# The result store of each expert tile moves from ScalarE's DMA queue to GpSimd's, and VectorE takes two weight splits earlier

## The chip, the cores and the metric

The kernel runs on one core of a Trainium2 chip. The metric is the device time of one execution in microseconds. Before the change three runs gave a median of 1417.94 us (1413.96 to 1418.27). TensorE is called PE, VectorE DVE, ScalarE ACT, GpSimd POOL and SyncE SP. "ACTq" or "POOLq" in a row is the sequencer of that engine, which runs register work and issues DMAs in the order of the engine's program.

## The reference, cut to what matters

One layer of a streaming encoder is computed for 1024 prompt tokens and 32 sample tokens, in float32. What the change touches is the mixture of experts: each token takes two of 16 SwiGLU experts.

```
for e in range(N_EXPERTS):
    hid = jax.nn.silu(xt @ W_gate_e[e]) * (xt @ W_up_e[e])
    y = y + combine[:, e:e + 1] * (hid @ W_down_e[e])
```

The inner size is 1024, the hidden size 512, so an expert's three matrices are 6.3 MB.

## The kernel before

The program is a row of phases with barriers between them: conditioning, the mixers, output projection with the router, experts (`phase_experts`), and a last phase that combines two expert rows per token (`phase_combine`). The change lies in `phase_experts`.

The router sorts the tokens by expert, and each expert's list is worked off in tiles of 128 tokens. Every engine runs the same two nested loops at run time: over the experts x, and over the tiles of an expert. Their bounds are read from a small table `plan` in SBUF with `value_load` (lines 1547 and 1548). All tiles but the last of an expert run in an inner loop, the last one behind it. Here there are 24 tiles for 16 experts: eight experts have one tile and eight have two. t counts tiles.

A tile on PE (lines 1730 to 1776): 48 matmuls of 512 columns for gate and up (two halves of 24), with the transposes of the first half's hidden rows inside the second half (`turn_h(0)`, line 1741). Then `turn_x(t)` (line 1728): eight transposes of `x_rows`, the rows of the tile that comes next. Then 24 matmuls of the down product into `ps_y`, with `turn_h(1)` among them. A float32 product is made of three: high by high, high by low, low by high parts.

ACT makes the high parts of the weights (`split`, line 1612, in six pairs of chunks), the silu, the high parts of the transposed rows and hidden values, and copies `ps_y` to the SBUF tile `y` (line 1651). Behind the last pair it issues the store of `y` to the scratch tensor in HBM (line 1655). In the last tile of an expert ACT and DVE split the next expert's weights, pair by pair: a splitting tile. In another tile they don't. DVE makes the low parts (line 1670), waits for ACT's silu and multiplies it with the up half (`product`, line 1691), and makes the low parts of hidden values and rows.

SP loads the weights: pair p of the next expert once the low part of pair p is made. POOL gathers the rows of the tokens. There is one buffer `x_rows`, so POOL in its tile t waits until `turn_x(t - 1)` has read it (`xt_done` at least t + 1), copies a column of the list to `index` (line 1582) and issues an indirect DMA (line 1586), whose rows `turn_x(t)` reads. Beside this POOL does nothing in the phase. The order on each engine is the order of the code, and no engine passes a wait in it.

Of the kernel before, what the change touches and what calls it, by code (L numbers as in the profile page):

```python
# [27 lines left out]
P = 128  # L28
# [25 lines left out]
SLOTS = 2 * NTOK  # L54
# [7 lines left out]
PRIMED = 4  # L62
# [69 lines left out]
def carry(e, idle):  # L132

    e.sem_inc(idle, 1)


def f32(ap):
    return ap.bitcast(F32)
# [1362 lines left out]
def phase_experts(nc, s):  # L1501
# [8 lines left out]
    with ExitStack() as ctx:  # L1510
# [16 lines left out]
        y = sb("y", [P, D])  # L1527
# [11 lines left out]
        y_done, y_stored, idle = sem("y_done"), sem("y_stored"), sem("idle")  # L1539
        block = ctx.enter_context(nc.Block())  # L1540
        a = s.args
        ident = s.const("ident")
# [15 lines left out]
        @block.sync  # L1558
        def _(sp):
            sp.dma_start(lists[:, 0:NE * NT], s.list_scr.rearrange("(p n) o -> p (n o)", p=P)).then_inc(lists_in, 16)  # L1560

            for n in range(RAW // 2):
                sp.sem_inc(raw_in[n], 64)
            for c in range(RAW, CH):
                load_chunk(sp, s, 0, c, raw[c], raw_in[c // 2])
            with sp.Fori(1, NE) as x:
                for c in range(CH):
                    if c % 2 == 0:
                        sp.wait_ge(lo_done, sp.snap(x * PAIRS + (c // 2 + 1 - PAIRS)))
                        carry(sp, idle)  # L1570
                    load_chunk(sp, s, sp.snap(x * 1), c, raw[c], raw_in[c // 2])

        @block.gpsimd
        def _(pool):

            for semaphore in (y_done, hid_done, hlo_done):
                pool.sem_inc(semaphore, PRIMED)
            pool.memset(lists[:, NE * NT:], 0)
            pool.wait_ge(lists_in, 16)

            def gather(column, n):
                pool.tensor_copy(index[:, :], lists[:, column]).then_inc(index_done, 1)  # L1582
                pool.wait_ge(index_done, n)
                if not isinstance(n, int):
                    carry(pool, idle)
                pool.indirect_dma_start(out=x_rows[:, :], out_offset=None, in_=s.h_scr[:, :],
                                        in_offset=bass.IndirectOffsetOnAxis(ap=index[:, 0:1], axis=0))\
                    .then_inc(x_in, 16)

            gather(slice(0, 1), 1)  # L1590

            def tile(x, t, j, last, last_expert):
                after = (x + 1) * NT if last else x * NT + j + 1
                column = slice(after, after + 1) if last_expert and last else bass.ds(pool.snap(after), 1)
                pool.wait_ge(xt_done, pool.snap(t + 1))
                carry(pool, idle)
                gather(column, pool.snap(t + 2))

            experts(pool, tile)
            total = pool.value_load(s.plan[0:1, 64 + NE - 1:64 + NE], min_val=0, max_val=32)  # L1600
            extra = pool.value_load(s.plan[0:1, 32 + NE - 1:32 + NE], min_val=0, max_val=8)
            pool.wait_ge(y_stored, pool.snap((total + extra + 2) * 16))
            carry(pool, idle)

        @block.scalar
        def _(act):
            def split(x, p, t):

                act.wait_ge(raw_in[p], act.snap(x * 64 + 64) if t is not None else 64)
                if t is not None:  # L1610
                    act.wait_ge(used, act.snap(t * CH + (2 * p + 2)))
                act.activation(w_hi[:, 2 * p:2 * p + 2], raw_pair[p], ACT.Copy).then_inc(hi_done, 1)  # L1612

            def x_high(t):

                act.wait_ge(xt_done, t + 2 if isinstance(t, int) else act.snap(t + 2))
                for n in range(2):
                    act.activation(x_hi[:, 4 * n:4 * n + 4, :], ps_x[n][:, :, :], ACT.Copy).then_inc(xhi_done, 1)

            def tile(x, t, j, last, last_expert):  # L1620
                splits = last and not last_expert
                after = act.snap(x + 1) if splits else None
                t2 = act.snap(t * 2)

                def pair(p):
                    if splits:
                        split(after, p, t)

                def silu(n):
                    act.wait_ge(used, act.snap(t * CH + 4 * (n + 1)))  # L1630
                    act.activation(act_g[:, n, :], ps_g[n][:, 0:256], ACT.Silu).then_inc(silu_done, 1)  # L1631

                def h_high(n):
                    act.wait_ge(ht_done, act.snap(t2 + (n + 1)))
                    act.activation(h_hi[:, 2 * n:2 * n + 2, :], ps_h[n][:, 0:2, :], ACT.Copy).then_inc(hhi_done, 1)

                pair(0)
                silu(0)
                pair(1)
                h_high(0)  # L1640
                pair(2)
                silu(1)
                x_high(t)
                h_high(1)
                pair(3)
                pair(4)
                start = act.value_load(s.plan[0:1, bass.ds(x, 1)], min_val=0, max_val=SLOTS)
                row = act.snap(start + j * P, min_val=0, max_val=SLOTS)
                act.wait_ge(used, act.snap(t * CH + CH))
                act.wait_ge(y_stored, act.snap(t * 16 + 16))  # L1650
                act.activation(y[:, :], ps_y.rearrange("p m n -> p (m n)"), ACT.Copy).then_inc(y_done, 1)
                pair(5)
                act.wait_ge(y_done, act.snap(t + (1 + PRIMED)))
                carry(act, idle)
                act.dma_start(s.y_scr[bass.ds(row, P), :], y[:, :]).then_inc(y_stored, 16)

            act.preload_act_table_set("silu_and_others")
            act.dma_start(s.y_scr[SLOTS:SLOTS + P, 0:P], ident).then_inc(y_stored, 16)
            for p in range(3):
                split(0, p, None)  # L1660
            x_high(-1)
            for p in range(3, PAIRS):
                split(0, p, None)
            experts(act, tile)

        @block.vector
        def _(dve):
            def split(x, p, first):
                dve.wait_ge(hi_done, p + 1 if first else dve.snap(x * PAIRS + (p + 1)))
                dve.tensor_tensor(w_lo[:, 2 * p:2 * p + 2], raw_pair[p], f32(w_hi[:, 2 * p:2 * p + 2]),  # L1670
                                  ALU.subtract).then_inc(lo_done, 1)

            def x_low(t):
                for n in range(2):
                    dve.wait_ge(xhi_done, 2 * t + n + 3 if isinstance(t, int) else dve.snap(t * 2 + (n + 3)))
                    last = dve.tensor_tensor(x_lo[:, 4 * n:4 * n + 4, :], ps_x[n][:, :, :],  # L1676
                                             f32(x_hi[:, 4 * n:4 * n + 4, :]), ALU.subtract)
                last.then_inc(xlo_done, 1)

            def tile(x, t, j, last, last_expert):  # L1680
                splits = last and not last_expert
                after = dve.snap(x + 1) if splits else None
                t2 = dve.snap(t * 2)

                def pair(p):
                    if splits:
                        split(after, p, False)

                def product(n):
                    dve.wait_ge(silu_done, dve.snap(t2 + (n + 1)))  # L1690
                    dve.tensor_tensor(hid[:, 256 * n:256 * n + 256], act_g[:, n, :], ps_g[n][:, 256:512],  # L1691
                                      ALU.mult).then_inc(hid_done, 1)

                def h_low(n):
                    dve.wait_ge(hhi_done, dve.snap(t2 + (n + 1)))
                    dve.tensor_tensor(h_lo[:, 2 * n:2 * n + 2, :], ps_h[n][:, 0:2, :],  # L1696
                                      f32(h_hi[:, 2 * n:2 * n + 2, :]), ALU.subtract).then_inc(hlo_done, 1)

                product(0)
                pair(0)  # L1700
                h_low(0)
                pair(1)
                product(1)
                pair(2)
                h_low(1)
                x_low(t)
                pair(3)
                pair(4)
                pair(5)

            for p in range(3):
                split(0, p, True)
            x_low(-1)
            for p in range(3, PAIRS):
                split(0, p, True)
            experts(dve, tile)

        @block.tensor
# [215 lines left out]
```

## Time and profile before

| | |
|---|---|
| median of three runs | 1417.94 us |
| the profiled execution | 1418.27 us |
| its span from first to last instruction | 1416.5 us |
| the experts phase on PE, first to last matmul | 916.6 to about 1350.2 us |
| PE busy in the span | 1147.4 us (81%) |
| DVE, ACT, POOL busy in the span | 840.7, 643.7, 216.3 us |
| PE busy between 916.5 and 1353.0 | 429.97 of 436.50 us |

A single profiled execution is behind all rows, and it is the slowest of the three by 0.33 us against the median. The chain that ended last covers only the last phase, so the experts phase is read from the waits, the stretches of time and the instructions in order of time. Lines with L and a number are lines of the kernel before. Busy matmuls overlap in the records: one of 512 columns is shown with 0.39 us while they start every 0.23 us.

### The profile page before, as it was taken

How to read it: one execution, taken by the hardware profiler on the slowest of the kernel's cores; microseconds unless marked ns; L12 is line 12 of the kernel's file. 1: busy time of each engine (PE TensorE's matmuls, PEld its weight loads, DVE VectorE, ACT ScalarE, POOL GpSimd, SP SyncE). 2: the span in 40 equal slices, each digit the busy share in tenths (PEclk: the TensorE clock that was granted, in tenths of full speed). 3: DMA queues.
4: the chain of work that ended last, by engine and by line, in shares of the span. 5: the costliest groups of instructions: out<-in, count | busy, mean ns of one | idle time of the engine just before them, and what ended most of it. 6: DMA issues, size and time to landing. Idle time of an engine off the chain costs nothing. (4 is left out here: it accounts for less than half of the span.)

```text
span 1416.5 us, 24603 instructions
## 1 busy us (share of the span) xinstructions
PE 1147.4 (81%) x8079; PEld 957.2 (68%) x8080; DVE 840.7 (59%) x1669; ACT 643.7 (45%) x1154; POOL 216.3 (15%) x282
## 2 busy tenths in 40 slices
PE   4199887988799887988848997299999999999910
PEld 3198666967588675977536875188778888888800
DVE  3715872378613884268744676668865575756349
ACT  4424553445433553345442221357755565656324
POOL 0201220012200330023200011211101111111032
PEclk9699998999889998999969998599999999999965
DMA  8422221232012221223044341598997677976155
GB/s 333 129 72 56 72 72 47 68 94 72 19 52 82 68 72 51 63 78 117 13 146 127 101 123 56 187 362 280 372 367 270 237 240 268 365 252 238 60 206 208
DMA packets 202841, 215.79 MB, mean 152 GB/s; under 512 B 15640, under 2 KB 167952, under 8 KB 202480
## 3 DMA queue, kind: packets, MB, share of 16 engines
q1 hardware_dynamic: 180400, 174.89, 38.6%
q0 software_dynamic: 6576, 21.77, 4.3%
q10 hardware_dynamic: 15792, 18.06, 3.6%
q8 instruction: 57, 0.93, 0.3%
q14 instruction: 16, 0.13, 0.0%
HBM read 187.89 MB, written 26.79 MB: 152 GB/s over the span
## 5 line engine op out<-in xcount | busy, mean ns | idle before, releaser
L710 PE MATMUL mixers_ps_proj<-early_h_hi,mixers_w_hi 128*128 128x352 f32 x384 | 130.5, 340 | 37.2 <-POOL mixers_a_hg L486 27.6
L1755 PE MATMUL experts_ps_g<-experts_w_hi,experts_x_hi 128*128 128x512 f32 x384 | 152.9, 398 | 2.2 <-DVE experts_x_lo L1676 2.2
L1757 PE MATMUL experts_ps_g<-experts_w_hi,experts_x_lo 128*128 128x512 f32 x384 | 150.6, 392 | 0.0
L1756 PE MATMUL experts_ps_g<-experts_w_lo,experts_x_hi 128*128 128x512 f32 x384 | 150.2, 391 | 0.0
L736 PE MATMUL mixers_ps_proj<-mixers_w_hi,early_h_hi 128*128 128x512 f32 (+1 forms) x288 | 127.2, 442 | 9.9 <-DVE mixers_w_lo L864 9.9
L499 POOL TENSOR_TENSOR mixers_k_lv<-mixers_decay,mixers_hk 128x1024 f32<-128x1024 f32 (+2 forms) x40 | 79.3, 1987 | 342.6 <-ACT mixers_decay L575 342.6
L711 PE MATMUL mixers_ps_proj<-early_h_lo,mixers_w_hi 128*128 128x352 f32 x384 | 128.4, 334 | 0.0
L712 PE MATMUL mixers_ps_proj<-early_h_hi,mixers_w_lo 128*128 128x352 f32 x384 | 128.2, 334 | 0.0
L737 PE MATMUL mixers_ps_proj<-mixers_w_lo,early_h_hi 128*128 128x512 f32 (+1 forms) x288 | 120.6, 419 | 0.0
L738 PE MATMUL mixers_ps_proj<-mixers_w_hi,early_h_lo 128*128 128x512 f32 (+1 forms) x288 | 119.4, 415 | 0.0
L1670 DVE TENSOR_TENSOR experts_w_lo<-experts_raw_more,experts_w_hi 128x2048 fp32r<-128x2048 f32 x48 | 108.5, 2289 | 9.0 <-ACT experts_w_hi L1612 7.6
L1670 DVE TENSOR_TENSOR experts_w_lo<-all_raw,experts_w_hi 128x2048 fp32r<-128x2048 f32 x48 | 109.6, 2287 | 6.7 <-ACT experts_w_hi L1612 6.7
L1612 ACT ACTIVATE experts_w_hi<-all_raw 128x2048 fp32r<-128x2048 f32 x48 | 91.8, 1915 | 28.0 <-PE experts_ps_g L1757 16.7
L710 PEld LDWEIGHTS mixers_ps_proj<-early_h_hi,mixers_w_hi 128*128 128x128 f32 x384 | 76.7, 200 | 39.7 <-POOL mixers_a_hg L486 27.7
L864 DVE TENSOR_TENSOR mixers_w_lo<-all_raw,mixers_w_hi 128x1024 fp32r<-128x1024 f32 x32 | 43.4, 1368 | 93.5 <-ACT mixers_w_hi L533 93.5
L1612 ACT ACTIVATE experts_w_hi<-experts_raw_more 128x2048 fp32r<-128x2048 f32 x48 | 90.1, 1910 | 1.0 <-DMA experts_raw_more<-in_W_down_e_dram 0.7
L1755 PEld LDWEIGHTS experts_ps_g<-experts_w_hi,experts_x_hi 128*128 128x128 f32 x384 | 72.6, 189 | 16.9 <-issue 2.6
L1757 PEld LDWEIGHTS experts_ps_g<-experts_w_hi,experts_x_lo 128*128 128x128 f32 x384 | 72.5, 189 | 15.7
L1756 PEld LDWEIGHTS experts_ps_g<-experts_w_lo,experts_x_hi 128*128 128x128 f32 x384 | 72.8, 189 | 14.5
L1582 POOL COPY experts_index<-experts_lists 128x1 int32 (+1 forms) x25 | 27.5, 1100 | 353.3 <-PE experts_ps_x L1728 351.7
L1771 PE MATMUL experts_ps_y<-experts_w_hi,experts_h_hi 128*128 128x512 f32 x192 | 79.6, 415 | 2.0 <-DVE experts_h_lo L1696 2.0
L1691 DVE TENSOR_TENSOR experts_hid<-experts_act_g,experts_ps_g 128x256 f32<-128x256 f32 x48 | 20.2, 421 | 101.5 <-ACT experts_act_g L1631 100.2
(267 smaller groups left out, 2615.0 us busy)
## 6 DMA issues: line engine op xcount, KB each, us to landing
experts_raw_more<-in_W_down_e_dram SPq DMA_DIRECT2D x128, 256.0 KB
all_raw<-in_W_gate_e_dram SPq DMA_DIRECT2D x96, 256.0 KB, 7.0
all_raw<-in_W_up_e_dram SPq DMA_DIRECT2D x96, 256.0 KB, 7.5
all_raw<-in_W_in_dram SPq DMA_DIRECT2D x32, 512.0 KB, 5.4
all_raw<-in_W_ada_dram SPq DMA_DIRECT2D x32, 512.0 KB, 5.3
y_scratch<-experts_y ACTq DMA_DIRECT2D x24, 512.0 KB, 6.2
condition_w_ada_in<-in_W_ada_dram SPq DMA_DIRECT2D x4, 2048.0 KB, 11.0
experts_raw_more<-in_W_gate_e_dram SPq DMA_DIRECT2D x32, 256.0 KB
```

The source lines that it names most:

```text
L710: pe.matmul(out, whi, xhi, start=(k == 0), stop=False)
L711: pe.matmul(out, whi, xlo, start=False, stop=False)
L712: last = pe.matmul(out, wlo, xhi, start=False, stop=(k == KD - 1))
L736: pe.matmul(out, xhi, whi, start=(k == 0), stop=False)
L737: pe.matmul(out, xhi, wlo, start=False, stop=False)
L738: last = pe.matmul(out, xlo, whi, start=False, stop=(k == KD - 1))
L1612: act.activation(w_hi[:, 2 * p:2 * p + 2], raw_pair[p], ACT.Copy).then_inc(hi_done, 1)
L1670: dve.tensor_tensor(w_lo[:, 2 * p:2 * p + 2], raw_pair[p], f32(w_hi[:, 2 * p:2 * p + 2]), ALU.subtract).then_inc(lo_done, 1)
L1755: pe.matmul(out, x_hi[:, k, :], w_hi[:, c, at], start=(k == 0), stop=False)
L1756: pe.matmul(out, x_hi[:, k, :], w_lo[:, c, at], start=False, stop=False)
L1757: ins = pe.matmul(out, x_lo[:, k, :], w_hi[:, c, at], start=False, stop=(k == KD - 1))
L1771: pe.matmul(ps_y[:, m, :], h_hi[:, f, :], w_hi[:, 8 + f, at], start=(f == 0), stop=False)
```

## The change

Three edits. The store of `y` leaves ACT's program and stands in POOL's tile, behind the gather, with the wait for the previous store, the wait for ACT's copy of this tile (`y_done`) and the reading of `plan` that its address needs. The one store of the identity ahead of the loops, which primes the count of stores, moves along. On DVE `pair(0)` stands ahead of `product(0)` and `pair(1)` ahead of `h_low(0)`.

```diff
@@ POOL
             gather(slice(0, 1), 1)
 
+            pool.dma_start(s.y_scr[SLOTS:SLOTS + P, 0:P], ident).then_inc(y_stored, 16)
+
             def tile(x, t, j, last, last_expert):
+                start = pool.value_load(s.plan[0:1, bass.ds(x, 1)], min_val=0, max_val=SLOTS)
+                row = pool.snap(start + j * P, min_val=0, max_val=SLOTS)
+
                 after = (x + 1) * NT if last else x * NT + j + 1
                 column = slice(after, after + 1) if last_expert and last else bass.ds(pool.snap(after), 1)
                 pool.wait_ge(xt_done, pool.snap(t + 1))
                 carry(pool, idle)
                 gather(column, pool.snap(t + 2))
+                pool.wait_ge(y_stored, pool.snap(t * 16 + 16))
+                pool.wait_ge(y_done, pool.snap(t + (1 + PRIMED)))
+                carry(pool, idle)
+                pool.dma_start(s.y_scr[bass.ds(row, P), :], y[:, :]).then_inc(y_stored, 16)
@@ ACT
                 h_high(1)
                 pair(3)
                 pair(4)
-                start = act.value_load(s.plan[0:1, bass.ds(x, 1)], min_val=0, max_val=SLOTS)
-                row = act.snap(start + j * P, min_val=0, max_val=SLOTS)
                 act.wait_ge(used, act.snap(t * CH + CH))
                 act.wait_ge(y_stored, act.snap(t * 16 + 16))
                 act.activation(y[:, :], ps_y.rearrange("p m n -> p (m n)"), ACT.Copy).then_inc(y_done, 1)
                 pair(5)
-                act.wait_ge(y_done, act.snap(t + (1 + PRIMED)))
-                carry(act, idle)
-                act.dma_start(s.y_scr[bass.ds(row, P), :], y[:, :]).then_inc(y_stored, 16)
 
             act.preload_act_table_set("silu_and_others")
-            act.dma_start(s.y_scr[SLOTS:SLOTS + P, 0:P], ident).then_inc(y_stored, 16)
@@ DVE
+                pair(0)
                 product(0)
-                pair(0)
+                pair(1)
                 h_low(0)
-                pair(1)
                 product(1)
                 pair(2)
                 h_low(1)
```

POOL's program before, at the end of one expert's last tile and the head of the next expert's loop (L1586 is the gather, L1554 the end of the loop over experts, L1547 and L1548 the reads of `plan`):

```order
L1582 ISA [waits experts_xt_done]
L1582 COPY experts_index<-experts_lists 128x1
L1583 REGISTER_ALU
L1586 DMA experts_x_rows<-h_scratch,experts_index 128x1024 [waits experts_index_done]
L1554 REGISTER_ALU
L1554 COMPARE_AND_BRANCH
L1547 TENSOR_LOAD all_plan
L1547 ISA x2
L1548 TENSOR_LOAD all_plan
```

The same place in the changed program, where L1606 is the store:

```order
L1586 DMA experts_x_rows<-h_scratch,experts_index 128x1024 [waits experts_index_done]
L1603 ISA
L1604 REGISTER_ALU [waits experts_y_stored]
L1606 ISA [waits experts_y_done]
L1606 DMA y_scratch<-experts_y 128x1024
L1554 REGISTER_ALU
L1554 COMPARE_AND_BRANCH
L1547 TENSOR_LOAD all_plan
L1547 ISA x2
L1548 TENSOR_LOAD all_plan
```

Between the gather of one tile and the wait for `xt_done` of the next there now stand the wait for ACT's copy and the store.

DVE's program at the start of a splitting tile, before (L1670 the low part of a pair, L1691 `product`, L1696 `h_low`):

```order
L1690 ISA
L1691 TENSOR_TENSOR experts_hid<-experts_act_g,experts_ps_g 128x256
L1669 ISA
L1670 TENSOR_TENSOR experts_w_lo<-all_raw,experts_w_hi 128x2048
L1696 TENSOR_TENSOR experts_h_lo<-experts_ps_h,experts_h_hi 128x256
```

and in the changed program, with line numbers three higher:

```order
L1672 ISA
L1673 TENSOR_TENSOR experts_w_lo<-all_raw,experts_w_hi 128x2048
L1693 ISA
L1694 TENSOR_TENSOR experts_hid<-experts_act_g,experts_ps_g 128x256
L1672 REGISTER_ALU
L1673 TENSOR_TENSOR experts_w_lo<-all_raw,experts_w_hi 128x2048
L1699 TENSOR_TENSOR experts_h_lo<-experts_ps_h,experts_h_hi 128x256
```

A split of 2048 columns now stands ahead of `product` and another ahead of `h_low`.

## Rows read from the trace of the kernel before

**Rows 1.** Stretches: us, busy time of each engine, PE's granted clock, DMA share, GB/s.
```profile
916.50:1353.00 436.50, 429.97 (x2016) 353.44 (x2016) 274.84 (x237) 256.03 (x261) 51.18 (x47) 0.99 0.79 272
1010.00:1050.00 40.00, 36.59 (x170) 29.16 (x170) 32.59 (x25) 29.11 (x27) 4.01 (x4) 1.00 1.07 370
```

**Rows 2.** Waits of PE and POOL, 917 to 1353: total us, times, longest.
```profile
PE experts_ps_h L1741 <- DVE experts_hid L1691: 1.7, 2, 0.9
...
POOL experts_index L1582 <- PE experts_ps_x L1728: 343.2, 23, 17.2
```

**Rows 3.** ACT in order of time, 972 to 977: start us, us, what, [idle before].
```profile
972.30 1.03 ACT L1651 ACTIVATE experts_y<-experts_ps_y 128x1024 f32<-128x1024 f32 x1 [0.23 <-PE experts_ps_y L1773]
973.22 1.91 ACT L1612 ACTIVATE experts_w_hi<-experts_raw_more 128x2048 fp32r<-128x2048 f32 x1
973.64 0.34 ACTq L1655 DMA_DIRECT2D y_scratch<-experts_y  x1
976.55 1.92 ACT L1612 ACTIVATE experts_w_hi<-all_raw 128x2048 fp32r<-128x2048 f32 x1 [1.42 <-PE experts_ps_g L1757]
```

**Rows 4.** PE in order of time: `turn_h(0)` and `turn_x` of one tile.
```profile
980.18 0.38 PE L1741 MATMUL experts_ps_h<-all_consts_sb,experts_hid 128*128 128x128 f32 x2
...
983.15 1.03 PE L1728 MATMUL experts_ps_x<-all_consts_sb,experts_x_rows 128*128 128x128 f32 x8
```

**Rows 5.** POOL in order of time: the index copy of two tiles.
```profile
948.96 0.18 POOL L1582 COPY experts_index<-experts_lists 128x1 int32 x1 [14.02 <-PE experts_ps_x L1728]
...
966.70 1.98 POOL L1582 COPY experts_index<-experts_lists 128x1 int32 x1 [15.80 <-PE experts_ps_x L1728]
```

**Rows 6.** POOL's sequencer between two experts, lines 1554 and 1548.
```profile
L1554 POOLq ALU_OP  x1: 32/32/32, 969.3 to 969.3; - x1
...
L1548 POOLq SEQ_ASSERT  x1: 18/18/18, 970.7 to 970.7; - x1
```

**Rows 7.** ACT's read of the plan for the store address (min/median/max ns).
```profile
L1647 ACTq TENSOR_LOAD <-all_plan x24: 272/278/293, 934.0 to 1346.2; - x24
```

**Rows 8.** DVE in order of time: the low part of pair 5.
```profile
975.16 2.29 DVE L1670 TENSOR_TENSOR experts_w_lo<-experts_raw_more,experts_w_hi 128x2048 fp32r<-128x2048 f32 x1 [0.37 <-ACT experts_w_hi L1612]
```

**Rows 9.** Gathers of the phase, line 1586, and their landing; then the stores, line 1655.
```profile
L1586 POOL DMA_INDIRECT experts_x_rows<-h_scratch,experts_index x25: 967/972/2507, 905.1 to 1328.0; - x25
...
DMA to landing us min/median/max: 4.3/7.1/8.1
L1655 ACTq DMA_DIRECT2D y_scratch<-experts_y x24: 338/338/403, 938.2 to 1351.8; - x24
...
DMA to landing us min/median/max: 2.7/6.2/6.8
```

**Rows 10.** The gather of 2507 ns beside DVE's work, then its own landing.
```profile
1309.00 2.29 DVE L1670 TENSOR_TENSOR experts_w_lo<-all_raw,experts_w_hi 128x2048 fp32r<-128x2048 f32 x1
1309.63 2.51 POOL L1586 DMA_INDIRECT experts_x_rows<-h_scratch,experts_index  x1 [0.79 <-POOL experts_index L1582]
DMA to landing us min/median/max: 5.8/5.8/5.8
```

**Rows 11.** PE behind a gap of 3.22 us, and the granted clock just after.
```profile
404.18 0.43 PE L710 MATMUL mixers_ps_proj<-early_h_hi,mixers_w_hi 128*128 128x352 f32 x1 [3.22 <-ACT mixers_hk L559]
405.60:408.60 3.00, 3.00 (x12) 3.00 (x12) 0.00 (x0) 0.00 (x0) 0.00 (x0) 0.50 0.00 0
```

**Rows 12.** Two other gaps of PE, in mixers and experts.
```profile
224.49 0.56 PE L832 MATMUL mixers_ps_ot<-all_consts_sb,mixers_normed 128*128 128x128 f32 x2 [2.86 <-ACT mixers_normed L616]
224.90:228.20 3.30, 2.56 (x11) 1.46 (x10) 2.40 (x6) 0.64 (x1) 0.00 (x0) 0.50 0.23 65
1022.00 0.44 PE L1741 MATMUL experts_ps_h<-all_consts_sb,experts_hid 128*128 128x128 f32 x2 [0.90 <-DVE experts_hid L1691]
```

**Rows 13.** The phase's end: the last store, the next phase's first gather.
```profile
1351.79 0.34 ACTq L1655 DMA_DIRECT2D y_scratch<-experts_y  x1
...
1357.61 0.94 POOL L1820 DMA_INDIRECT combine_y<-y_scratch,all_slot  x1 [28.68 <-PEq L1782]
```

## The prediction

> **What bounds the kernel now.** I read the stretches first. Over the experts phase PE is busy 429.97 of 436.50 us at a granted clock of 0.99, its full level of 2.4 GHz; DVE has 275, ACT 256, POOL 51 us [rows 1]. PE sets the pace, and all that the edits can give back is 6.5 us. Of that 3.4 us lie between 1010 and 1050, where the DMA share is 1.07 at 370 GB/s: several experts of one tile in a row ask for weights faster than they come. Then the waits: PE's are short (the longest 0.9 us), and POOL waits 343 us for PE's row transposes, 23 times [rows 2]. Its idle time looks free to take. So I followed a tile in order of time, to see what POOL's next instruction is for.
>
> **The clock of a tile.** All offsets count from the start Y of ACT's copy of `ps_y`, 972.30 in the tile shown [rows 3]. A period is 17.74 us (966.70 less 948.96, [rows 5]). In the next tile `turn_h(0)` starts at 980.18 = Y + 7.9 and `turn_x` at 983.15 = Y + 10.85 [rows 4]; from there to the next Y it is 17.75 - 10.85 = 6.9 us. `turn_x(t)` reads rows that POOL's tile t gathers. Before, that gather is issued as soon as `turn_x(t - 1)` is done, some 7 us ahead of Y, so it lands around Y with 10 us to spare.
>
> **The store on POOL, the main term.** POOL's tile t - 1 now ends with a wait for ACT's copy of tile t - 1. Queued behind it on POOL are the store, the loop's head, the index copy and the gather that `turn_x(t)` waits for. So this gather can't start before Y + 1.03 (the copy's length, [rows 3]), where it was free 7 us ahead of Y. Step by step, behind a splitting tile:
> - The store is issued about Y + 1.35, as on ACT (973.64 - 972.30, [rows 3]). Its descriptors on POOL are not in the trace. The nearest rows are 0.34 us on ACT's queue, 0.97 us for a gather on POOL and 2.5 us for a gather beside DVE's work [rows 9, 10]. I take 0.97.
> - The end of the loop and its head on POOL's sequencer run from 969.3 to 970.7, about 1.45 us [rows 6], and the reading of the store's row, 0.28 us and its register work on ACT, some 0.5 us [rows 7]. They run beside the descriptors, so the index copy is ready at about Y + 1.2 + 1.45 + 0.5 = Y + 3.2.
> - At that time DVE makes the low part of pair 5, from 975.16 to 977.45, Y + 2.86 to 5.15 [rows 8]. The index copy takes 0.18 us alone and 1.98 us beside such a split [rows 5]: I let it end with the split, at Y + 5.2, whatever the store's descriptors cost up to 3.8 us.
> - The gather follows 0.79 us later [rows 10], at Y + 5.95, and lands 7.1 us after its issue (4.3 to 8.1, [rows 9]). The weights of the next expert are under way then, so I take the median: Y + 13.05.
> - `turn_x` wanted it at Y + 10.85. PE stalls 13.05 - 10.85 = 2.2 us.
>
> There are 23 steps from a tile to the next. In 15 the earlier tile splits, in 8 it is the first tile of an expert with two. Behind those 8 no split stands on DVE, the loop is the short one and the transfers are idle: Y + 1.35 + 0.97 + 0.3 + 0.18 + 0.79 = Y + 3.6, and with 4.3 us Y + 7.9, with 7.1 us Y + 10.7. No stall by either. Of the 15, 8 lead to a tile without splits: 2.2 us each, 17.6. The other 7 lead to a splitting tile. There DVE's pair 0 now starts as soon as ACT has made its high part, by Y + 5.2 to 6.2, and can hold the gather itself: one gather beside a split took 2.51 us in place of 0.97, 1.54 more, though it landed 5.8 us after its issue [rows 10]. I take half of the 1.54: 3.0 us each, 21.0. The bounds for a stall are 5.95 + 5.8 - 10.85 = 0.9 and 5.95 + 1.54 + 8.1 - 10.85 = 4.7.
>
> The Trainium skill (SBUF — State Buffer, Who interferes with whom) says that a `tensor_tensor` with both inputs in SBUF contends only with a GpSimd instruction that reads SBUF, and infers that descriptor generation isn't held by it. The index copy's 1.98 us agrees; the gather's 2.51 us [rows 10] doesn't agree with the inference, perhaps since a gather reads its index. By the inference the 7 stalls would be 2.2 us too, 5.6 us less in the sum.
>
> **The clock of PE.** A gap of 3.22 us was followed by a stretch at 0.50, and one of 2.86 us as well; one of 0.90 us wasn't, the stretch around it has 1.00 [rows 1, 11, 12]. 0.50 is 1.2 GHz. The half-clock stretch measured is 3.0 to 3.3 us long at least, in which half the work is done: 1.65 us lost, and between `turn_x` and the next Y it lies on PE's path. Gaps of 2.2 to 3.0 us lie near the 2.86: I take three stalls in four, 15 x 0.75 x 1.65 = 18.6 us; bounds none and 25.
>
> **What is given back.** With periods longer by 2 us or more the weights have time, so the 3.4 us lost between 1010 and 1050 go: -3.4.
>
> **The two moved splits on DVE.** In a tile that splits behind one that doesn't, ACT has pair 0 early and DVE is idle, so the split fits in front of `product(0)`. Where both split, ACT's pair 0 ends at 976.55 + 1.92 = 978.47 [rows 3]; a split of 2.29 us [rows 8] and a product of some 0.4 bring `product(0)` to 981.2, 1.0 us past 980.18 [rows 4]. But PE then stalls at `turn_x` in the same tile for rows that don't depend on it, and the 1.0 goes into that wait. Cost nothing here; if the gather were in time it would be up to 7 x 1.0 = 7 us, less what ACT gains by not issuing the store (0.34 us and its waits, about 0.6 from the end of the copy). The other side: the weights of pairs 0 and 1 are asked for somewhat earlier, worth at most the 3.4 counted above.
>
> **ACT without the store.** Its sequencer has 0.6 us less behind pair 5 and 0.5 us less ahead of the copy. ACT is 256 of 436 us busy and PE waits for it in no row: nothing. The identity store at the phase's start moves beside ACT's table load and behind POOL's first gather: nothing waits for it for 30 us.
>
> **The end.** The last store is issued at 1351.79 and lands 2.7 us later, and the barrier follows [rows 9, 13]. On POOL the idle transfers give 4.3 for a gather, 1.6 more; a store of known rows may cost as little as 0. I take 1.2. The Trainium skill (DMA: Bandwidth & Descriptors, Latency and other measured facts) gives about 1 us to the first byte by software descriptors and 0.6 by hardware. By that it would be 0.4, and the sum 0.8 less.
>
> **The sum.** 17.6 + 21.0 + 18.6 - 3.4 + 1.2 = 55.0 us. On the profiled execution, 1416.5 us of span and 1418.27 in all, that is 1473.3; this execution lies 0.3 above the median, so 1473 us against it, 3.9% slower.
>
> **The rivals.**
> 1. The gather is late but PE's clock stays up: 55.0 - 18.6 = 36.4, 1454 us. For it: the gaps are shorter than those with a drop shown, and PE is denser here. Against it: 2.2 to 3.0 is far nearer to 2.86 than to 0.90. Chance 0.27.
> 2. The gather is later than I say: it shares POOL's one queue with the store just ahead and lands 8.1 us after issue, and DVE's pair 0 holds it each time: 8 x 3.25 + 7 x 4.7 = 59, with 25 for the clock and the rest as above 81, so 1499 us. Chance 0.17.
> 3. The gather lands in time, because the index copy slips in ahead of pair 5's split and the transfer takes 4.3 us: Y + 3.2 + 0.2 + 0.8 + 4.3 = 8.5. Then only the late `product(0)` is left, 7 x (1.0 - 0.6) - 3.4 + 1.2 = about +1: 1419 us, no change. Against it: 3.2 lies inside the split, not ahead of it, and the transfers are busy. Chance 0.03.
> 4. The other side: as 3, but the earlier requests for weights and the freed ACT win back what the DMA-bound stretch lost while `product(0)` is in time, -3.4 to -6.5: 1412 us. It decides at a landing before Y + 10.85 in all 15 steps. Chance 0.03.
>
> The forecast itself has 0.50. A change of 0.3% (4.3 us) is about what a measurement tells from none. Slower by more: 0.50 + 0.27 + 0.17 = 0.94; same 0.03; faster 0.03. The range reaches to rival 1 with a smaller stall (15 x 1.2 without a clock drop and the rest is 16 us; I stop at 1438, which leaves out a tenth) and up to rival 2: 1438 to 1500.
>
> **What would show it.** Right: PE's waits name the row gather at the row transposes, 15 times, 2 to 3 us, none behind the 8 tiles without splits; the store stands in POOL's rows about 1.35 us behind ACT's copy and the index copy ends with the split of pair 5; the period behind a splitting tile is 20 to 22.5 us and 17.75 behind the others; short stretches at 0.50 appear within the phase; the stretch with full DMA share is gone. Wrong: gathers issued ahead of Y + 5, or landing before `turn_x`; stalls at `turn_h(0)` that are larger than those at `turn_x`; a clock of 1.00 throughout. What would break the forecast most is the landing time, of which one microsecond moves the sum by 15.

## The result

| | before | changed |
|---|---|---|
| median | 1418.11 us (4 runs, 1413.96 to 1420.4) | 1491.88 us (4 runs, 1484.89 to 1498.19) |
| ratio | | 1.0522 (95% interval 1.0469 to 1.0576) |
| the profiled execution | 1418.27 us | 1478.94 us |
| its span, mean granted clock | 1416.5 us, 0.905 | 1477.3 us, 0.899 |

The change costs 74 us. I predicted 55 more, 1473 us in a range of 1438 to 1500. The direction and the main wait are right and the time lies inside the range, but it lies nearer to rival 2 (1499) than to the forecast. Each experiment below stands beside runs of the kernel before from its own batch. The ratios are estimates over all the runs and not quotients of the two medians; the two differ by up to 0.3%. The profiled execution of the changed kernel is the fastest of five, 61 us above its counterpart; a second profile, taken with the last experiments, has a span of 1483.8 us.

### The profile page after: what moved, and what is told of

Its sections match the earlier page's. It is cut to its first block and busy times, and to the rows that moved or that the text cites. A ratio compares the mean times of both kernels' runs of the same rounds, so it can differ in the third digit from the quotient of the medians.

```text
span 1477.3 us, 24630 instructions
## 1 busy us (share of the span) xinstructions
PE 1162.9 (79%) x8079; PEld 966.4 (65%) x8080; DVE 840.9 (57%) x1669; ACT 642.4 (43%) x1154; POOL 214.3 (15%) x307
## 5 line engine op out<-in xcount | busy, mean ns | idle before, releaser
L1621 ACT ACTIVATE experts_w_hi<-all_raw 128x2048 fp32r<-128x2048 f32 x48 | 91.6, 1911 | 11.4 <-PE experts_ps_g L1760 11.3
L1774 PE MATMUL experts_ps_y<-experts_w_hi,experts_h_hi 128*128 128x512 f32 x192 | 84.6, 440 | 0.0
L1731 PE MATMUL experts_ps_x<-all_consts_sb,experts_x_rows 128*128 128x128 f32 x200 | 34.1, 326 | 61.8 <-DMA experts_x_rows<-h_scratch,experts_index 61.8
L1775 PE MATMUL experts_ps_y<-experts_w_lo,experts_h_hi 128*128 128x512 f32 x192 | 79.3, 413 | 0.0
```

The source lines that it names most:

```text
L1774: pe.matmul(ps_y[:, m, :], h_hi[:, f, :], w_hi[:, 8 + f, at], start=(f == 0), stop=False)
```

## The profile after

The lines of the changed program stand 3 higher on PE and DVE (`turn_x` is L1731), ACT's copy is L1658, and on POOL the store is L1606 and its read of `plan` L1595.

Stretches, as [rows 1]: the experts phase, then the stretch that was bound by transfers, then the piece behind one stall.

```profile
910.50:1411.00 500.50, 449.67 (x2016) 366.07 (x2016) 275.45 (x238) 255.62 (x261) 51.42 (x71) 0.96 0.71 237
1010.00:1050.00 40.00, 35.23 (x155) 28.35 (x153) 29.76 (x22) 27.49 (x23) 6.60 (x6) 0.96 0.89 299
1077.50:1080.50 3.00, 3.00 (x10) 2.29 (x9) 0.00 (x0) 1.33 (x3) 0.00 (x0) 0.52 0.00 0
```

PE had 6.5 us idle in the phase, now it has 50.8, and its granted clock in it is 0.96 where it was 0.99. Its work is the same 2016 matmuls, shown 20 us longer: that is the clock. Waits between 935 and 1415 (total us, times, longest), as [rows 2]:

```profile
POOL y_scratch L1606 <- ACT experts_y L1658: 357.1, 23, 17.0
...
POOL experts_index L1582 <- issue: 51.3, 23, 3.5
PE experts_ps_x L1731 <- DMA experts_x_rows<-h_scratch,experts_index: 41.3, 14, 3.5
...
PE experts_ps_h L1744 <- DVE experts_hid L1694: 6.4, 7, 1.1
```

POOL's long wait has changed its object: it was for PE's row transposes, 343.2 us, now it is for ACT's copy of the same tile. What was cover ahead of the gather is now spent ahead of the store. The chain behind it, in the step from a splitting tile to one without splits that starts with Y = 1062.30 (POOL, ACT, DVE and PE in order of time, as [rows 3, 5, 8]):

```profile
1062.30 1.03 ACT L1658 ACTIVATE experts_y<-experts_ps_y 128x1024 f32<-128x1024 f32 x1 [0.21 <-PE experts_ps_y L1776]
1064.17 0.57 POOL L1606 DMA_DIRECT2D y_scratch<-experts_y  x1 [16.64 <-ACT experts_y L1658]
1065.16 2.29 DVE L1673 TENSOR_TENSOR experts_w_lo<-experts_raw_more,experts_w_hi 128x2048 fp32r<-128x2048 f32 x1 [0.35 <-ACT experts_w_hi L1621]
1068.19 0.18 POOL L1582 COPY experts_index<-experts_lists 128x1 int32 x1 [3.45 <-issue]
1069.18 0.97 POOL L1586 DMA_INDIRECT experts_x_rows<-h_scratch,experts_index  x1 [0.81 <-POOL experts_index L1582]
1076.36 1.09 PE L1731 MATMUL experts_ps_x<-all_consts_sb,experts_x_rows 128*128 128x128 f32 x8 [3.05 <-DMA experts_x_rows<-h_scratch,experts_index]
```

The index copy does not lie beside the split of pair 5, as I had it; it comes 0.74 us after the split's end at 1067.45. What POOL did in its 3.45 us of "issue" is on its sequencer: the read of `plan` for the store's row. First that read in this step, then all 24 (min/median/max ns):

```profile
L1595 POOLq TENSOR_LOAD <-all_plan x1: 1572/1572/1572, 1066.0 to 1066.0; - x1
...
L1595 POOLq TENSOR_LOAD <-all_plan x24: 283/992/1725, 899.8 to 1392.8; - x24
```

1066.0 + 1.57 = 1067.6: in this step the read ends with the split. In other steps it ends up to 1.0 us ahead of the split's end; in 14 of the 15 steps behind a splitting tile it takes 0.8 to 1.7 us, in the first one 0.34. Register work, 0.66 us, and the 0.18 us copy come after that in a row, and so the gather goes at Y + 6.88 and not at 5.95. That the split by itself holds the read is not shown. The read of line 1547, 1.5 us ahead of this one, lies beside the split of pair 4 in all 15 steps and is never slow, while DVE's own read of the same line is (min/median/max ns):

```profile
L1547 POOLq TENSOR_LOAD <-all_plan x15: 285/293/303, 933.0 to 1375.1; - x15
...
L1547 DVEq TENSOR_LOAD <-all_plan x15: 307/1017/1893, 934.1 to 1376.1; - x15
```

What goes with POOL's slow reads in this trace is a read by DVE's sequencer at the same time. Of the 44 reads of POOL beside a split (lines 1547, 1548 and 1595) the 19 that overlap such a read take 0.42 to 1.73 us, the other 25 take 0.28 to 0.35. No experiment separates the two.

From the gather it is 7.1 us to the landing, which is what I took, and PE starts at Y + 14.06 where it wanted 10.85.

In the steps between two splitting tiles the gather is held as well. DVE's split of pair 0, the gather, the landing of that gather, and PE, with Y = 1014.59:

```profile
1021.09 2.29 DVE L1673 TENSOR_TENSOR experts_w_lo<-all_raw,experts_w_hi 128x2048 fp32r<-128x2048 f32 x1 [1.34 <-issue]
1021.56 2.67 POOL L1586 DMA_INDIRECT experts_x_rows<-h_scratch,experts_index  x1 [0.81 <-POOL experts_index L1582]
DMA to landing us min/median/max: 8.4/8.4/8.4
1023.77 0.44 PE L1744 MATMUL experts_ps_h<-all_consts_sb,experts_hid 128*128 128x128 f32 x2 [1.14 <-DVE experts_hid L1694]
1030.04 1.97 PE L1731 MATMUL experts_ps_x<-all_consts_sb,experts_x_rows 128*128 128x128 f32 x8 [3.07 <-DMA experts_x_rows<-h_scratch,experts_index]
```

Six of the seven gathers of this kind take 2.4 to 2.8 us, and PE starts at Y + 15.0 to 15.6.

Behind a tile without splits there is no stall, as forecast. With Y = 1084.87, the gather is issued at Y + 3.95 (forecast 3.6) and lands 4.4 us later, before it is wanted; that period is 17.75 us, and the other seven are 17.73 to 17.77.

```profile
1086.73 0.57 POOL L1606 DMA_DIRECT2D y_scratch<-experts_y  x1 [16.57 <-ACT experts_y L1658]
1087.82 0.18 POOL L1582 COPY experts_index<-experts_lists 128x1 int32 x1 [0.52 <-issue]
1088.82 0.97 POOL L1586 DMA_INDIRECT experts_x_rows<-h_scratch,experts_index  x1 [0.82 <-POOL experts_index L1582]
```

**An account of the phase.** From the instructions in order of time I take, for each of the 23 steps, two numbers: how far beyond Y + 10.86 `turn_x` starts (the stall), and how far beyond 6.9 us the time from there to the next Y is (the rest, which is the lower clock and, in before, the wait for weights). The last column is in us, of medians of the same batch. Sums and counts, in us, for all profiles of this study:

| kernel | stalls: sum, count | rest: sum, steps with 1.2 or more | median against before |
|---|---|---|---|
| before | 0.2, 0 | 5.0, 2 (weights) | |
| changed | 51.5, 14 | 17.8, 11 | +73.8 |
| changed, second profile | 53.7, 14 | 20.2, 11 | +75.1 |
| old DVE order | 50.1, 14 | 19.4, 10 | +68.1 |
| ten more matmuls | 56.9, 15 | 13.0, 7 | +67.3 |
| plan read behind the gather | 38.5, 14 | 5.6, 3 | +41.6 |
| wait alone | 34.0, 14 | 5.5, 3 | +32.5 |
| store one tile later, new DVE order | 5.6, 5 short ones | 1.2, 0 | +6.7 |
| the same, old DVE order | -0.2, 0 | 3.2, 2 (weights) | +3.2 |
| DVE order alone | 8.5, 7 short ones | 1.0, 0 | +4.9 |

Of the changed kernel's 61 us in the profiled executions, 51.3 are stalls, 12.8 the rest and 2.7 the end; 6.0 go off again because the phase happened to begin 6 us earlier in that execution, ahead of anything that the change touches.

## The experiments

Two theories stood after the result. **A**: the chain from ACT's copy over POOL's program to the gather makes the stalls, and the clock falls behind them. **B**: a store whose descriptors GpSimd makes is dear of itself.

### The wait alone

```diff
@@ POOL, kernel before; the store stays on ACT
                 gather(column, pool.snap(t + 2))
+                pool.wait_ge(y_done, pool.snap(t + (1 + PRIMED)))
+                carry(pool, idle)
```

> The kernel before with one edit: POOL waits in its tile for ACT's copy of the same tile, behind the gather; the store itself stays on ACT, DVE keeps its old order. Theory A (POOL's in-order queue makes the gather late, the store's own work is beside the point): the index copy comes at Y + 4 to 5.2 behind a splitting tile instead of 7 us ahead of Y, the gather 0.8 us later, PE stalls at the row transposes in about 14 steps by 1.5 to 2.5 us, clock drops included 40 to 65 us slower than before, most of the 74. Rival B (the store made by POOL in software, its descriptors and its place in the gather's own queue, is what costs): within 5 us of the kernel before.

Measured: 1443.22 us against 1410.77, ratio 1.0216 (1.019 to 1.0243). A wait that does nothing costs 32 us. Its row for PE, then POOL's copy and gather behind the split of pair 5, for Y = 1050.61:

```profile
PE experts_ps_x L1730 <- DMA experts_x_rows<-h_scratch,experts_index: 31.7, 14, 2.6
...
1053.47 2.29 DVE L1672 TENSOR_TENSOR experts_w_lo<-experts_raw_more,experts_w_hi 128x2048 fp32r<-128x2048 f32 x1 [0.36 <-ACT experts_w_hi L1614]
1054.36 1.45 POOL L1582 COPY experts_index<-experts_lists 128x1 int32 x1 [17.09 <-issue]
1056.59 0.97 POOL L1586 DMA_INDIRECT experts_x_rows<-h_scratch,experts_index  x1 [0.79 <-POOL experts_index L1582]
```

Here the end of the chain is the one I predicted for the change: the copy, not a read, lies beside the split and ends with it at Y + 5.2, the gather goes at Y + 5.98 for the predicted 5.95, and `turn_x` starts at Y + 13.0 to 13.7 for the predicted 13.05. (The copy starts at Y + 3.1 to 4.3, and there is no store and no read of its row ahead of it, so this run doesn't test the first steps of the forecast.) No gather at a stall is held. The stall is 2.4 us at the median, and only 3 of 14 were followed by a loss of 1.6 us. So A's mechanism is shown, and nearly half the loss needs no store on POOL. But it came out below the 40 to 65 expected, since the clock mostly held. Rival B had allowed it 5 us at most.

### The old DVE order

```diff
@@ DVE, changed kernel
-                pair(0)
                 product(0)
-                pair(1)
+                pair(0)
                 h_low(0)
+                pair(1)
```

> The changed kernel with DVE's old order: only the store is moved. Theory A: the order on DVE is hidden in the wait at the row transposes or nearly so, 65 to 80 us slower than before; the gathers of splitting tiles are held less by DVE since pair 0 comes behind the product (0.97 us in place of 2.4 to 2.8), so up to 10 us less than the changed kernel. Rival C (the new DVE order makes a good part of the loss): under 55 us slower than before.

Measured: 1478.87 us against 1410.77, ratio 1.0456 (1.0392 to 1.0519). `turn_h(0)` is back at Y + 7.88 in every tile and the stalls stay, 50.1 us. So the store makes nearly all of the loss. Of the seven gathers between splitting tiles four are still held (2.6 to 3.05 us) and three are not; I had expected none.

### The DVE order alone

```diff
@@ DVE, kernel before
+                pair(0)
                 product(0)
-                pair(0)
+                pair(1)
                 h_low(0)
-                pair(1)
```

> The kernel before with the new order on DVE alone. Theory A: PE stalls at the first transposes of the hidden rows in the seven splitting tiles behind a splitting tile, 0.6 to 1.6 us each, partly won back in the stretch bound by the weight transfers: 0 to 7 us slower than before. Rival C: 20 us or more slower. Rival D (the earlier requests for weights help): up to 3 us faster.

Measured: 1415.7 us against 1410.77, ratio 1.0035 (1.0014 to 1.0055). PE waits for `product(0)`:

```profile
PE experts_ps_h L1741 <- DVE experts_hid L1691: 6.8, 7, 1.7
```

That is about the bound of 7 x 1.0 us that I gave for a gather in time. Alone it costs 5 us; beside the stalls it costs the difference between two ratios whose intervals touch, 1.0522 and 1.0456, so no more than that is known. Rivals C and D fall.

### The store one tile later

```diff
@@ POOL, changed kernel: tile t stores the result of tile t - 1
+            held = pool.alloc_register("held_row")
...
+            def store_held(copies):
+                pool.wait_ge(y_done, copies)
+                carry(pool, idle)
+                at = pool.snap(held, min_val=0, max_val=SLOTS)
+                pool.dma_start(s.y_scr[bass.ds(at, P), :], y[:, :]).then_inc(y_stored, 16)
...
                 gather(column, pool.snap(t + 2))
-                pool.wait_ge(y_stored, pool.snap(t * 16 + 16))
-                pool.wait_ge(y_done, pool.snap(t + (1 + PRIMED)))
-                carry(pool, idle)
-                pool.dma_start(s.y_scr[bass.ds(row, P), :], y[:, :]).then_inc(y_stored, 16)
+                store_held(pool.snap(t + PRIMED))
+                start = pool.value_load(s.plan[0:1, bass.ds(x, 1)], min_val=0, max_val=SLOTS)
+                pool.reg_mov(held, pool.snap(start + j * P, min_val=0, max_val=SLOTS))
...
+            store_held(pool.snap(total + extra + (1 + PRIMED)))
```

> The changed kernel, but POOL stores in its tile t the result of tile t - 1 (the row is kept in a register, the last tile is stored behind the loops), so the gather is never behind a copy that isn't made yet; the store is made in software on POOL as in the changed kernel, and DVE has the new order. Theory A: no stall at the row transposes; within 6 us of the kernel before, either way, the rest being the late product on DVE and a slower last store of about 1 us. Rival B: 40 us or more slower than before, gathers land 8 us or more after their issue.

Measured: 1417.5 us against 1410.77, ratio 1.0036 (1.002 to 1.0052), so 6.7 us by the medians and 5.1 by the ratio for the 6 expected. The stores are POOL's, with the same kind of descriptors, and no `turn_x` waits for rows. B falls. What PE still waits for in the phase is the late `product(0)`:

```profile
PE experts_ps_h L1750 <- DVE experts_hid L1700: 4.4, 5, 1.3
```

### The same with the old DVE order

> POOL stores the result of the tile before in each tile (its wait for ACT's copy is then long met), and DVE keeps the order of the kernel before. Theory A (the harm is the chain from ACT's copy to the gather, and what was left in the skewed version was DVE's order): 1.000 to 1.002 of the kernel before, no wait of PE longer than 1 us at the row transposes or at turn_h(0); 0 to 3 us over it for the last store. Rival B (a store by software descriptors costs something of its own): 1.003 to 1.005 as with the new order. A third, that ACT's relief shows once nothing else hides it: 0.998 or less.

Measured: 1414.5 us against 1411.34, ratio 1.0019 (1.0003 to 1.0035). The phase from the first to the last copy is 411.6 us (before 413.7), so the +3 isn't in it. It is at the end: from ACT's last copy to the end of the span there are 70.3 us, before 66.1. This is the best version with the store on POOL, and it doesn't beat the kernel before. ACT's relief bought nothing that the time shows.

The expectation says that POOL's wait for ACT's copy is "long met" here. It isn't, and the store goes out no later than in the changed kernel. With Y = 1075.15, POOL's gather and store:

```profile
1072.37 0.97 POOL L1586 DMA_INDIRECT experts_x_rows<-h_scratch,experts_index  x1 [0.81 <-POOL experts_index L1582]
1076.93 0.57 POOL L1601 DMA_DIRECT2D y_scratch<-experts_y  x1 [3.59 <-ACT experts_y L1664]
```

POOL waits 3.59 us for the copy and stores at Y + 1.8. What differs is what has gone ahead of that wait: the gather that the next `turn_x` needs is already issued, and the one behind it can't go before that `turn_x` anyway.

### The plan read behind the gather

```diff
@@ POOL, changed kernel
             def tile(x, t, j, last, last_expert):
-                start = pool.value_load(s.plan[0:1, bass.ds(x, 1)], min_val=0, max_val=SLOTS)
-                row = pool.snap(start + j * P, min_val=0, max_val=SLOTS)
...
                 gather(column, pool.snap(t + 2))
+                start = pool.value_load(s.plan[0:1, bass.ds(x, 1)], min_val=0, max_val=SLOTS)
+                row = pool.snap(start + j * P, min_val=0, max_val=SLOTS)
                 pool.wait_ge(y_stored, pool.snap(t * 16 + 16))
```

> The changed kernel with one move: POOL reads the store's row from the plan directly behind its gather, where POOL has time, not at the head of the tile, where the read stood between the store and the next index copy and was seen to take 1.0 to 1.7 us beside one of DVE's splits. Theory A (the chain store, head, read, index copy, gather sets each stall): the index copy ends with pair 5's split at Y + 5.2 and the gather goes at about Y + 6.0 in place of 6.8, some 0.8 us less in each of 14 stalls, so about 10 to 15 us faster than the changed kernel (ratio to the kernel before 1.035 to 1.045), turn_x at Y + 12.9 to 13.6 behind a splitting tile. Rival B (the landing alone sets it, and the read is hidden): within 3 us of the changed kernel, ratio 1.045 to 1.055.

Measured: 1452.95 us against 1411.34, ratio 1.0303 (1.028 to 1.0325), with the changed kernel at 1486.45 beside it. Moving two lines by one gather gives back 33.5 us where I expected 10 to 15. The read takes 0.29 us at the median and is off the path to the gather; in eight tiles without splits it takes 0.78 us or more, with no split beside it. All gathers behind splitting tiles go at Y + 6.0. Two such steps, with Y = 1035.62 and Y = 1011.62, DVE's pair 0 and the gather each:

```profile
L1600 POOLq TENSOR_LOAD <-all_plan x24: 284/290/872, 908.6 to 1368.5; - x24
...
1041.64 0.98 POOL L1586 DMA_INDIRECT experts_x_rows<-h_scratch,experts_index  x1 [0.82 <-POOL experts_index L1582]
1041.79 2.29 DVE L1672 TENSOR_TENSOR experts_w_lo<-all_raw,experts_w_hi 128x2048 fp32r<-128x2048 f32 x1 [1.01 <-issue]
...
1017.44 2.29 DVE L1672 TENSOR_TENSOR experts_w_lo<-all_raw,experts_w_hi 128x2048 fp32r<-128x2048 f32 x1 [0.66 <-issue]
1017.63 2.95 POOL L1586 DMA_INDIRECT experts_x_rows<-h_scratch,experts_index  x1 [0.81 <-POOL experts_index L1582]
```

Issued 0.15 us ahead of the split the gather takes 0.98 us; issued 0.19 us behind its start it takes 2.95. The Trainium skill (SBUF — State Buffer, Who interferes with whom) says that issue order, not the shape of the operation, decides who blocks; the trace agrees for the gather, with these two rows. The split takes 2.29 us in both, so it isn't held by a gather that came first. In the ten profiles all 33 gathers that start 0.07 to 0.99 us behind the start of a split take 2.2 to 3.1 us and end 0.84 to 0.86 us behind that split's end; the four that start 0.02 or 0.03 us behind it, and all that start ahead of it, take 0.96 to 1.01. The 0.8 us of the read decided that race in five of seven steps: held gathers fall from 7 to 2, stalls from 53.7 to 38.5 us. And the rest falls from 20.2 to 5.6: where the wait for rows is 2.7 us or less, the clock mostly held. So half of the gain is the shorter chain with its race, and half is the clock. Of the 75 us of this batch the empty wait is 32, the place of the read 33.5, and some 9 are left for the store itself, the held gathers and the phase's end; the parts come from two batches, so the last one is rough.

### Ten more matmuls in the gap

```diff
@@ PE, changed kernel, ahead of turn_x(t)
+                pe.wait_ge(y_done, pe.snap(t + PRIMED))
+                if not last:
+                    for _ in range(10):
+                        pe.matmul(ps_y[:, 0, :], x_hi[:, 0, :], w_hi[:, 0, 0:512], start=True, stop=True)
                 turn_x(t)
-                pe.wait_ge(y_done, pe.snap(t + PRIMED))
```

The matmuls write `ps_y`, so PE's wait for ACT's copy of the tile before moves ahead of them, in every tile; it was met some 10 us earlier.

> The changed kernel with ten more matmuls of 512 columns ahead of turn_x in the first tile of each expert with two tiles; they write ps_y, which the down product then overwrites, so they are added work. They fill about 2.3 us of the 3 us in which PE waits for the rows. Theory A (about 1.6 us of each of these periods is the clock that falls behind the gap): turn_x comes when it did, the time from turn_x to the next Y is 6.9 us in these eight tiles and not 8.5, seven periods 1.6 us shorter, the eighth (no stall there) 2.3 us longer: about 7 to 11 us faster than the changed kernel, ratio to the kernel before 1.038 to 1.045, mean clock up. Rival B (the 1.6 us has another cause, such as rows landing late one by one): no gain, 0 to 3 us slower, and 8.5 us from turn_x to Y stays.

Measured: 1478.63 us, ratio 1.0472 (1.0453 to 1.049), 7.8 us faster than the changed kernel on the same chip, with more work. The ratio lies above the 1.038 to 1.045 expected, since the changed kernel itself is at 1.0533 in this batch; the 7 to 11 us between the two are met. PE around one such `turn_x`, and the stretch behind it:

```profile
1074.90 2.43 PE L1767 MATMUL experts_ps_y<-experts_w_hi,experts_x_hi 128*128 128x512 f32 x10
1078.26 1.09 PE L1731 MATMUL experts_ps_x<-all_consts_sb,experts_x_rows 128*128 128x128 f32 x8 [0.94 <-DMA experts_x_rows<-h_scratch,experts_index]
1079.40:1082.40 3.00, 3.00 (x15) 2.43 (x14) 0.99 (x3) 1.46 (x3) 0.00 (x0) 1.00 0.00 0
```

The rows come no sooner, but the gap is 0.94 us and the clock 1.00, where the changed kernel has 0.52 in the same place. In all seven stalled steps of this kind `turn_x` to the next Y is 6.96 or 6.97 us; in the two profiles of the changed kernel 5 and 4 of the seven take 8.5 or more. The step that had no stall is 2.3 us longer, as expected. The clock term is shown.

### The changed kernel once more

> The changed kernel once more, on the chip of the three beside it, as their yardstick. Both theories: 1.047 to 1.058 of the kernel before, the execution that is profiled about 74 us behind it, with 13 or 14 stalls at turn_x and turn_x to Y 8.5 us in most of them.

Measured: 1486.45 us against 1411.34, ratio 1.0533 (1.051 to 1.0555). It has 14 stalls again, and is the row "changed, second profile" of the account.

## Why the prediction was right, and where it was not

1. **The main chain** is the one predicted: PE's waits name the gather 14 times at `turn_x`, none behind the eight tiles without splits. The wait alone gives its times from the split's end on. One reading was wrong and changed nothing in the sum: the gather of before was not issued 7 us ahead of Y, and it had not 10 us to spare. The index copy, which is held too, stands in between ([rows 5]). The gather behind it, of the step with Y = 972.30, and its landing:

```profile
969.47 0.97 POOL L1586 DMA_INDIRECT experts_x_rows<-h_scratch,experts_index  x1 [0.79 <-POOL experts_index L1582]
DMA to landing us min/median/max: 7.9/7.9/7.9
```

   It is issued 2.8 us ahead of Y and lands at Y + 5.0, 5.8 us ahead of `turn_x`. Over the 23 steps of before the gather goes 2.8 to 5.9 us ahead of Y and has 5.5 to 11.3 us to spare.
2. **"The index copy is ready at about Y + 3.2"** failed. I priced the reading of the store's row by ACT's row of 278 ns [rows 7], 0.5 us with its register work, and let only the copy be held by the split. On POOL the read itself is slow in that place, 1.57 us in the step shown, and what follows it comes behind the split in a row: gathers at Y + 6.3 to 7.0 (6.0 in the first step) for 5.95. The experiment with the read behind the gather prices this step, with all that hangs on it, at 33.5 us. It is the step on which the size went wrong, and the trace of before had a warning in a row that I hadn't taken: the same kind of read at ACT's loop head takes up to four times as long as the one I priced by (min/median/max ns).

```profile
L1548 ACTq TENSOR_LOAD <-all_plan x16: 286/542/1167, 917.7 to 1317.3; - x16
```

  The row of 278 ns was of a place where no split happened to stand.
3. **The store's issue.** Predicted at Y + 1.35 with 0.97 us, measured at Y + 1.87 with 0.57. The ends nearly agree, 2.44 for 2.32, but the forecast went by another time: it let POOL's sequencer go on to the loop's end at Y + 1.2. It goes on at Y + 1.9, and the whole head takes longer than the 1.45 us:

```profile
L1554 POOLq ALU_OP  x1: 32/32/32, 1064.2 to 1064.2; - x1
```

   So the read of `plan` starts at Y + 3.7 (1066.0) where the forecast's own steps give Y + 2.65, ahead of the split of pair 5 (Y + 2.86). This late microsecond is a second part of what went wrong in step 2. How long a read at Y + 2.65 would have taken no run shows; the read of line 1548, at Y + 2.85, took 0.28 to 0.73 us. The Trainium skill's inference (SBUF — State Buffer, Who interferes with whom), that descriptor generation isn't held by a `tensor_tensor`, holds for this store: one at 992.9 took 0.57 us beside splits that ran back to back from 988.99 to 993.48. For the gather it doesn't hold, by the rows above.
4. **The hold of the gather** in the steps between splitting tiles: I took half of 1.54. It was the whole, 1.45 to 1.86 us, in six of seven, since step 2 had moved the gather behind pair 0's start; landings there are 8.1 to 8.7 us behind the issue. The size follows from when the split ends, not from a fixed price, as the 33 held gathers above show. Rival 2 had this. With the gather at Y + 6.0 it is held in 2 of 7, so the half wasn't wrong for the time that I had.
5. **The count.** 14 stalls, not 15: behind the last splitting tile no weights are under way, the gather goes at Y + 6.03 and `turn_x` starts on time. I had not asked which of the 15 comes last.
6. **The clock.** Predicted 11.25 drops of 1.65 us, 18.6; measured 11 of some 1.6, 17.8. That agreement owes something to luck. In the five profiles with stalls and unchanged PE work, a drop (1.5 us or more) followed 0 of 6 waits for rows under 2 us, 4 of 22 from 2.0 to 2.5, 6 of 11 from 2.5 to 3.0, 19 of 22 from 3.0 to 3.5 and 9 of 9 above. In exactly these 38 steps the granted clock falls below 1.00 behind `turn_x`; in the other 32 it stays at 1.00. For stalls of 2.2 us, which I forecast for eight steps, three in four is far too many; the real stalls were longer, where it is about right. Stalls as predicted would have cost what the wait alone does.
7. **What is given back.** The stretch with a full DMA share is gone, 1.07 to 0.89, and the two periods of 19.96 and 19.90 us in which before lost 2.2 and 2.1 us are now set by stalls. No experiment prices this by itself.
8. **The end.** I took 1.2 us. From ACT's last copy to the first gather of the next phase there were 1357.61 - 1350.45 = 7.16 us, now there are 1418.61 - 1408.57 = 10.04: 2.9 more. Both rows of after:

```profile
1410.44 0.57 POOL L1606 DMA_DIRECT2D y_scratch<-experts_y  x1 [14.85 <-ACT experts_y L1658]
1418.61 0.96 POOL L1823 DMA_INDIRECT combine_y<-y_scratch,all_slot  x1 [7.60 <-PEq L1785]
```

9. **DVE's order** cost nothing by the forecast, because the stall takes it in. `turn_h(0)` does come at up to Y + 9.2 (forecast 8.9), and alone that costs 5 us. Whether all of it vanishes beside the stalls isn't settled: the intervals with and without it touch.
10. **ACT's relief**: nothing, as forecast.

In one sum, against the second profile: stalls 53.7 for the predicted 38.6; the rest less that of before, 20.2 - 5.0 = 15.2, for 18.6 - 3.4 = 15.2; the end 3.9 for 1.2. So 15.1 of the 17.8 us of error are in the stalls, by steps 2, 3 and 4.

## What to carry to other kernels

Before an instruction with a wait is put on a queue that "only waits", write down what stands behind it there and how much cover that has: here a gather had 5.5 to 11.3 us to spare, and one wait for the current tile took all of it; the same wait behind the next gather takes none. A stall is not linear in the delay. Near 2.5 us of PE's idling, another 0.8 us on the chain brought held gathers and a lower clock with it and cost 2.4 us per stall on average (33.5 us over 14), so every small read between a late wait and the thing waited for belongs elsewhere.

## What the runs showed of the hardware

- A sequencer's read of one number of `plan` in SBUF isn't of one price. In the changed kernel POOL's read of line 1595 took 0.28 to 0.29 us in the eight tiles without a split beside it and 0.34 to 1.73 in the 15 with one. A split isn't enough for it: the reads of line 1547 took 0.29 beside splits. Nor is it needed: with the read behind the gather, eight of 24 took 0.78 us or more in tiles without splits. It isn't POOL alone: ACT's reads at its loop head reached 1.17 us in the kernel before. Why is not settled.
- The store on POOL's queue took 567 ns of descriptors in 24 cases with hardly a spread (to 583), in 15 of them beside a split; gathers took 0.97 or, when issued 0.07 us or more behind the start of a split, 2.2 to 3.1 us.
- POOL's store started 1.87 us behind the start of ACT's copy, ACT's own 1.34.
- One fall of the clock costs 1.6 us here, in two of eleven cases of the second profile 2.8.
